# Three of eight low-part subtractions moved from GpSimd to VectorE, and all sums of squares placed behind the last copy, in the input stage of a two-layer encoder step

## The chip, the cores and the metric

The kernel runs on one core of one Trainium2 chip. The metric is the device time of one execution in microseconds (us); lower is better. The core has five engines with a queue each, all in program order: PE (TensorE, matrix products), DVE (VectorE), ACT (ScalarE), POOL (GpSimd) and SP (SyncE, which here only issues DMAs). They synchronise with semaphores.

## What is computed

Two token streams, 512 prompt tokens and 32 sample tokens, go through two layers. The parts of a layer that matter here are the first lines of it:

```python
def rms_norm(x, g):
    xf = x.astype(jnp.float32)
    y = xf * lax.rsqrt(jnp.mean(xf * xf, axis=-1, keepdims=True) + EPS)
    return (y * g.astype(jnp.float32)).astype(x.dtype)

def trunk_layer(x, ...):
    h = rms_norm(x, norm1)
    a_q, a_k, a_v, b_q, b_k, b_v, i_q, i_k, i_w = split_cols(h @ w_in, PROJ_SPLITS)
    ...
    x = x + jnp.concatenate([o_a, o_b], axis=-1) @ w_out
    f, conv_new = conv_ffn(rms_norm(x, norm2), conv_state, w_up, conv_w, conv_b, w_down)
    return x + f, ...
```

The model width is 1024, so the transposed activations are eight tiles of 128 rows by 544 tokens. Everything is float32.

## The kernel before

**Products in three parts.** A float32 product is made of three faster ones. Each operand is split into a high part, which is the value rounded by a copy to the type fp32r, and a low part, which is the value less its high part. PE adds up high by high (L1177), low activation by high weight (L1178) and high activation by low weight (L1181). So each of the eight activation tiles needs a high part `h_hi` and a low part `h_lo`, and so does each weight block `w_hi`, `w_lo`.

**The input stage.** The input arrives as `x_nat` in four DMAs of two tiles each. For each tile j from 0 to 7:

1. PE transposes it into one of two PSUM tiles `a_ps` (L1131 for the prompt, L1132 for the sample tokens). From the third tile on it waits for `pro_free`, the count of tiles that DVE has copied out.
2. DVE copies it to `x_t` (L1476 and L1477) and counts up `pro_free`.
3. ACT multiplies it by the norm's gain into a buffer (L623) and rounds that into `h_hi` (L625, the function `x_high`). The buffer is `prob` for even tiles and `nraw` for odd ones, so ACT may begin tile j only when the low part of tile j-2 has been made. It also waits for `pro_free`. It then counts up `xg_done`.
4. POOL subtracts, `h_lo` is the buffer less `h_hi` (L641, the function `x_low`), and counts up `x_split`.

**The sum of squares.** The norm's scale is applied after the products, so it is needed only when they leave PSUM. DVE adds the squares of the eight tiles into `sq` (the function `squares`, L631 to L635): one multiplication for tile 0, a multiplication and an addition for each other tile, 15 instructions in all. The constant `EARLY = 3` places those of tiles 0, 1 and 2 each behind the tile's own copy, and those of tiles 3 to 7 (ten instructions) behind the copy of tile 7:

```python
for i in ([j] if j < EARLY else range(EARLY, KT) if j == KT - 1 else []):
    squares(dve, i)
```

The last one counts up `sqx_done`. PE waits for it with the step ("R", 1), which adds the squares over the partitions by a product with ones (L1210); the scale `rstd` follows on DVE and ACT (L1464, L922, L924, L1488, L1490, L1493).

**The order around it.** PE's list in layer 0 is: eight transposes, the product called ik (72 columns wide, eight tiles of six matmuls), the product iq 0 (128 wide), the step R, the product iq 1, then small transposes and the indexer's products (L1256), which need the scaled ik and iq 0. PE starts tile j of ik when `h_lo` of tile j is there.

**Weights.** Each product has a weight block, numbered in the order of use: 0 is ik, 1 is iq 0, 2 is iq 1, 3 is iq 2. There are two buffers of each kind. SP loads a block into `raw`, ACT rounds it to `w_hi` (L888) once the product two blocks back is finished, and POOL subtracts to make `w_lo` (L1691). A product waits for its `w_lo`. In the list of POOL stand the low parts of tiles 0 and 1, block 0, the low parts of tiles 2 to 7, block 1, block 2, block 3 and so on. SP may load block n when the `w_lo` of block n-2 is made.

Layer 1 and the second norm of each layer use `x_high`, `x_low` and `squares` too, in other places of the lists.

Of the kernel before, what the change touches and what calls it, by code (L numbers as in the profile page):

```python
# [30 lines left out]
F32 = mybir.dt.float32  # L31
F32R = mybir.dt.float32r
BF16 = mybir.dt.bfloat16
ALU = mybir.AluOpType
# [10 lines left out]
KT = DM // P  # L45
# [10 lines left out]
OUTSIDE = -3.0e38  # L56
TAKEN = -3.35e38
TAKEN_MAX = -3.2e38
EARLY = 3
AHEAD = KT - 2  # L60
X_CHUNKS = 4
LINE = 640
# [243 lines left out]
def trunk(nc, io, out):  # L306
# [31 lines left out]
    with ctx:  # L338
# [88 lines left out]
        def ev(name, keys, by=1):  # L427
            return Events(sem(name), keys, by)
# [12 lines left out]
        vcache_in = {k: ev("vcache_in_" + k, ["v"], 16) for k in "ab"}  # L441
        x_keys = of_layers(lambda st: st[0] == "X")
        x_order = [(l, st) for l, st in steps if st[0] == "X"]
        x_split = ev("x_split", x_keys)
        x_new = ev("x_new", [("wo", m) for m in range(KT)] + [("wd", m) for m in range(3 * KT)])
        xg_done = ev("xg_done", x_keys)
        norms = [("R", 1)] + [(k, 0) for k in ("bq", "bk")] + [(k, p) for p in range(1, PAIRS) for k in ("bq", "bk")] + [("R", 2)]
# [189 lines left out]
            if j == KT - 1:  # L637
                dve.sem_inc(sqx_done.sem, 1)

        def x_low(pool, j):  # L640
            pool.tensor_tensor(h_lo[:, j, :], prob_f(j), h_hi[:, j, :].bitcast(F32), ALU.subtract).then_inc(x_split.sem, 1)  # L641

        def freed(eng, l, key):
            eng.sem_inc(g_free[slot_of[(l, key)]].sem, 1)  # L644
# [225 lines left out]
        def _(act):  # L870
# [8 lines left out]
            for l, st in steps:  # L879
# [9 lines left out]
                elif k == "X":  # L889
# [12 lines left out]
                        act.wait_ge(g_full.sem, g_full.at(l, ("G", "bk", PAIRS - 1)))  # L902

                    if i >= 2:
                        act.wait_ge(x_split.sem, x_split.at(*x_order[i - 2]))
                    x_high(act, which, j)
                elif k == "S":
                    act.wait_ge(e_done.sem, e_done.at(l, ("E", st[1], st[2])))
# [209 lines left out]
        def _(pe):  # L1118
# [15 lines left out]
            for l, st in steps:  # L1134
# [18 lines left out]
                if k == "G":  # L1153
# [6 lines left out]
                    for j in range(st[3] * kt // 2, (st[3] + 1) * kt // 2):  # L1160
                        xh, xl = h_hi[:, j, :], h_lo[:, j, :]

                        if kind == "ik":
                            pe.wait_ge(x_split.sem, x_split.at(l, ("X", 1, j)))
                        if (kind, i) == ("ua", 0):
                            pe.wait_ge(x_split.sem, x_split.at(l, ("X", 2, j)))
                        if kind == "wd":
                            xh, xl = act_hi[:, j, :], act_lo[:, j, :]
                            if i % KT == 0:
                                pe.wait_ge(a_lo.sem, a_lo.at(l, sum(PARTS[:i // KT]) + j))  # L1170
                        if kind == "wo":
                            xh, xl = o_high(j), act_hi[:, j, :]
                            if i < 2:
                                pe.wait_ge(o_split.sem, o_split.at(l, j))
                        for a in range(2):
                            mov = slice(a * HALF, (a + 1) * HALF)
                            pe.matmul(g[0:c, a, 0:HALF], w_hi[:, s, j, 0:c], xh[:, mov], start=(j == 0), stop=False)  # L1177
                            pe.matmul(g[0:c, a, 0:HALF], w_hi[:, s, j, 0:c], xl[:, mov], start=False, stop=False)  # L1178
                        for a in range(2):
                            mov = slice(a * HALF, (a + 1) * HALF)  # L1180
                            mm = pe.matmul(g[0:c, a, 0:HALF], w_lo[:, s, j, 0:c], xh[:, mov], start=False, stop=(j == kt - 1))  # L1181
# [232 lines left out]
        def _(dve):  # L1414
# [13 lines left out]
            for l, st in steps:  # L1428
# [40 lines left out]
                elif k == "X":  # L1469
                    if st == ("X", 2, 0):  # L1470
                        dve.wait_ge(g_full.sem, g_full.at(l, ("N", "bk", PAIRS - 1)))
                    if st[1] == 1 and l == 0:

                        j = st[2]
                        dve.wait_ge(pro_full, j + 2)
                        dve.tensor_copy(x_t[:, j, 0:SEQ], a_pair[j % 2][:, 0, :])  # L1476
                        dve.tensor_copy(x_t[:, j, SEQ:TOK], a_pair[j % 2][:, 1, 0:DEC])  # L1477
                        dve.drain()
                        dve.sem_inc(pro_free, 1)
                        for i in ([j] if j < EARLY else range(EARLY, KT) if j == KT - 1 else []):  # L1480
                            squares(dve, i)
                        continue
                    if st == ("X", 1, 0):
                        dve.wait_ge(r_full.sem, r_full.last(l, ("R", 2)))
# [197 lines left out]
        @block.gpsimd  # L1682
        def _(pool):
            for l, st in steps:
                k = st[0]
                if k == "C":
                    n = st[1]
                    kt, c = unit_shape(n % NU)
                    pool.wait_ge(hi_done, n + 1)
                    s = n % SPLIT  # L1690
                    pool.tensor_tensor(w_lo[:, s, 0:kt, 0:c], raw[:, n % RAW, 0:kt, 0:c], w_hi[:, s, 0:kt, 0:c].bitcast(F32), ALU.subtract).then_inc(lo_done, 1)  # L1691
                elif k == "X":
                    pool.wait_ge(xg_done.sem, xg_done.at(l, st))
                    x_low(pool, st[2])
                elif k == "AP":
                    h = st[1]
                    for j in (1, 2):
                        o, w = ZB[j][0], SPLIT_W[j]
                        pool.wait_ge(s_hi.sem, s_hi.at(l, (h, j)))
                        pool.tensor_tensor(sp_lo[:, o:o + w], work[:, o:o + w], sp_hi[:, o:o + w].bitcast(F32), ALU.subtract).then_inc(s_lo.sem, 1)  # L1700
                elif k == "BR":
                    pool.wait_ge(b_rcp.sem, b_rcp.at(l, st[1]))
                    for i in (2 * st[1], 2 * st[1] + 1):
                        w = b_width(btiles[i])
                        pool.tensor_scalar(prob[:, i % 4, 0:w], prob[:, i % 4, 0:w], stat[:, i % 4, 3:4], 1.0, ALU.mult, ALU.mult).then_inc(b_nrm.sem, 1)  # L1705
# [44 lines left out]
```

## Time and profile before

| | us |
|---|---|
| median of 3 runs | 1671.88 |
| lowest and highest run | 1667.29, 1673.32 |
| the profiled execution | 1668.8 |
| its span, first to last instruction | 1667.0 |
| PE busy in it | 1585.5 (95%) |
| DVE, ACT, POOL busy | 956.7, 689.5, 628.6 |
| sum of squares begins, ends (layer 0) | 12.58, 40.23 |

A row of a timeline gives the start and the length of an instruction in us from the span's start, then the engine, the line of the kernel, the operation, and what it writes and reads. Behind it, in brackets, stands how long the engine was idle before and what ended that. "x4" means that four instructions of a kind are merged into a row; some matmul records are missing from the trace, so that counts of PE may be low.

### The profile page before, as it was taken

The page shows a single profiled execution, that of the slowest core. Times are in us where ns is not written, and L with a number is a line of the kernel's source. Part 1 is how long each engine was busy: PE and PEld are TensorE (multiplying, and loading weights), DVE is VectorE, ACT ScalarE, POOL GpSimd, SP SyncE. Part 2 cuts the span into 40 slices and gives each one's busy share as a digit, 9 for nine tenths or more (in the row PEclk, how much of TensorE's full clock was granted, in tenths as well). Part 3 has the DMA queues.
Part 4 walks back from the last instruction along what each step waited for, and adds up shares of the span by engine and source line. Part 5 has one row for each costly group of instructions (what it writes and reads, how often), then busy time and mean ns, then how long its engine had stood idle before and what let it go on. Part 6 is the DMA issues. An engine that isn't in the chain of part 4 may idle for free.

```text
span 1667.0 us, 29832 instructions
## 1 busy us (share of the span) xinstructions
PE 1585.5 (95%) x11762; PEld 1464.6 (88%) x11762; DVE 956.7 (57%) x1748; ACT 689.5 (41%) x1312; POOL 628.6 (38%) x346
## 2 busy tenths in 40 slices
PE   6999998888999999999999999988799999999998
PEld 5788886767999999999987888876699999999998
DVE  6657757754666346516757667666365651662461
ACT  4334554553354234314433354545434431442342
POOL 5223322323634344443552333223274444343432
PEclk9999999999999999999999999999899999999999
DMA  6323120221233323233233322111122323333223
GB/s 189 83 83 94 52 58 26 56 75 34 81 89 90 88 79 93 84 89 89 78 89 108 91 62 58 39 45 45 53 77 80 90 85 89 89 89 89 79 87 95
DMA packets 242178, 131.43 MB, mean 79 GB/s; under 512 B 10302, under 2 KB 236590, under 8 KB 242038
## 3 DMA queue, kind: packets, MB, share of 16 engines
q1 hardware_dynamic: 242038, 129.52, 27.2%
q8 instruction: 93, 1.52, 0.4%
q14 instruction: 47, 0.39, 0.1%
HBM read 117.59 MB, written 11.62 MB: 78 GB/s over the span
## 4 chain that ended last, share of the span: by engine, by line
PE 74%; DVE 12%; ACT 6%; issue 2%; DVEq 2%; POOL 2%; ACTq 1%; DMA 0%; SPq 0%
PE g_ps L1177 14%; PE g_ps L1178 13%; PE g_ps L1181 13%; PE a_ps L1178 7%; PE a_ps L1181 7%; PE a_ps L1177 7%; PE a_ps L1256 1%; DVE score L738 1%; ACT work L981 1%; PE a_ps L1270 1%; PE a_ps L692 1%; POOL w_lo L1691 1%; DVE top L735 1%; ACT w_hi L888 1%; PE a_ps L1377 1%
## 5 line engine op out<-in xcount | busy, mean ns | idle before, releaser
L1691 POOL TENSOR_TENSOR w_lo<-raw,w_hi 128x1024 fp32r<-128x1024 f32 (+2 forms) x210 | 504.4, 2402 | 716.9 <-ACT w_hi L888 716.5
L1177 PE MATMUL g_ps<-h_hi,w_hi 128*128 128x272 f32 (+1 forms) x1616 | 452.3, 297 | 8.1 <-DVEq L1572 2.9
L1178 PE MATMUL g_ps<-h_lo,w_hi 128*128 128x272 f32 (+1 forms) x1616 | 440.4, 291 | 0.0
L888 ACT ACTIVATE w_hi<-raw 128x1024 fp32r<-128x1024 f32 (+2 forms) x210 | 217.3, 1035 | 454.7 <-PE g_ps L1181 319.0
L1181 PE MATMUL g_ps<-h_hi,w_lo 128*128 128x272 f32 (+1 forms) x1616 | 337.4, 290 | 0.0
L1177 PEld LDWEIGHTS g_ps<-h_hi,w_hi 128*128 128x128 f32 (+1 forms) x1616 | 307.2, 190 | 22.4 <-issue 11.3
L1178 PEld LDWEIGHTS g_ps<-h_lo,w_hi 128*128 128x128 f32 (+1 forms) x1616 | 307.0, 190 | 1.4 <-issue 0.5
L1581 DVE SCALAR_TENSOR_TENSOR wts<-work,par,wts 128x546 f32<-128x546 f32 x176 | 201.1, 1143 | 100.0 <-ACT wts L1070 92.5
L1181 PEld LDWEIGHTS g_ps<-h_hi,w_lo 128*128 128x128 f32 (+1 forms) x1616 | 254.7, 189 | 0.0
L1177 PE MATMUL a_ps<-h_hi,w_hi 128*128 128x272 f32 x720 | 194.6, 288 | 0.0
L1178 PE MATMUL a_ps<-h_lo,w_hi 128*128 128x272 f32 x720 | 194.3, 289 | 0.0
L1181 PE MATMUL a_ps<-h_hi,w_lo 128*128 128x272 f32 x720 | 149.2, 288 | 0.0
L1178 PEld LDWEIGHTS a_ps<-h_lo,w_hi 128*128 128x128 f32 x720 | 135.5, 188 | 0.0
L1177 PEld LDWEIGHTS a_ps<-h_hi,w_hi 128*128 128x128 f32 x720 | 135.5, 188 | 0.0
L1181 PEld LDWEIGHTS a_ps<-h_hi,w_lo 128*128 128x128 f32 x720 | 112.6, 188 | 0.0
L1177 PE MATMUL g_ps<-act_hi,w_hi 128*128 128x272 f32 x364 | 99.2, 290 | 5.2 <-DVEq L1594 3.7
L1070 ACT ACTIVATE wts<-work,par 128x546 f32<-128x546 f32 x88 | 74.4, 845 | 61.2 <-DVEq L644 60.2
L1178 PE MATMUL g_ps<-act_lo,w_hi 128*128 128x272 f32 x364 | 98.2, 289 | 0.0
L1177 PE MATMUL a_ps<-act_hi,w_hi 128*128 128x272 f32 x340 | 92.2, 289 | 0.9 <-POOL w_lo L1691 0.9
L1705 POOL TENSOR_SCALAR prob<-prob,stat 128x128 f32<-128x128 f32 (+4 forms) x68 | 35.2, 530 | 150.2 <-DVE stat L1674 150.2
L1558 DVE TENSOR_TENSOR x_t<-x_t,g_ps 128x544 f32<-128x544 f32 x41 | 29.6, 721 | 108.5 <-PE g_ps L1181 107.8
L1178 PE MATMUL a_ps<-act_lo,w_hi 128*128 128x272 f32 x340 | 91.7, 289 | 0.0
(236 smaller groups left out, 2782.1 us busy)
## 6 DMA issues: line engine op xcount, KB each, us to landing
raw<-in_w_up SPq DMA_DIRECT2D x88, 512.0 KB, 3.8
raw<-in_w_in SPq DMA_DIRECT2D x56, 512.0 KB, 3.8
raw<-in_w_down SPq DMA_DIRECT2D x32, 512.0 KB, 3.7
raw<-in_w_out SPq DMA_DIRECT2D x16, 512.0 KB, 3.8
raw<-in_w_down SPq DMA_DIRECT2D x16, 384.0 KB, 3.6
x_nat<-in_x_prompt SPq DMA_DIRECT2D x4, 512.0 KB, 6.7
strip<-bias_line SPq DMA_DIRECT2D x8, 256.0 KB
out_p_av<-v_nat SPq DMA_DIRECT2D x4, 512.0 KB, 5.5
```

The costliest lines, as they stand in the source:

```text
L692: mm = pe.matmul(a_ps[3][d, c * P:SEQ], v_nat[:, c, p * P + e * HD:p * P + (e + 1) * HD], pair_weights(w, e, c), start=(c == 0), stop=(c = ...
L735: dve.max(top8[0:n, i, :], s)
L738: dve.match_replace(s, top8[0:n, i, :], s, TAKEN)
L888: act.activation(w_hi[:, n % SPLIT, 0:kt, 0:c], raw[:, n % RAW, 0:kt, 0:c], ACT.Copy).then_inc(hi_done, 1)
L1070: act.activation(cbuf[kind], ubuf[kind][:, 2:U], ACT.Identity, bias=par[:, 3, col:col + 1], scale=par[:, 2, col:col + 1]).then_inc(c_tap.s ...
L1177: pe.matmul(g[0:c, a, 0:HALF], w_hi[:, s, j, 0:c], xh[:, mov], start=(j == 0), stop=False)
L1178: pe.matmul(g[0:c, a, 0:HALF], w_hi[:, s, j, 0:c], xl[:, mov], start=False, stop=False)
L1181: mm = pe.matmul(g[0:c, a, 0:HALF], w_lo[:, s, j, 0:c], xh[:, mov], start=False, stop=(j == kt - 1))
L1558: dve.tensor_tensor(halves(x_t[:, m, :]), halves(x_t[:, m, :]), g, ALU.add)
L1581: dve.scalar_tensor_tensor(c, u[:, tap:tap + U - 2], par[:, tap, col:col + 1], c, ALU.mult, ALU.add)
L1691: pool.tensor_tensor(w_lo[:, s, 0:kt, 0:c], raw[:, n % RAW, 0:kt, 0:c], w_hi[:, s, 0:kt, 0:c].bitcast(F32), ALU.subtract).then_inc(lo_done, 1)
L1705: pool.tensor_scalar(prob[:, i % 4, 0:w], prob[:, i % 4, 0:w], stat[:, i % 4, 3:4], 1.0, ALU.mult, ALU.mult).then_inc(b_nrm.sem, 1)
```

## The change

The constant `EARLY` goes and a set `BY_VECTOR` names the tiles 1, 3 and 5 of layer 0's first norm. Their `x_low` is done by DVE, behind the copy of the next tile, and counts a semaphore of its own, `x_split_v`; POOL skips them. ACT (for tile j+2, which reuses the buffer) and PE (in the product ik) wait for whichever of the two semaphores the tile has. All 15 instructions of the squares stand behind the copy of tile 7. Layer 1 and the second norms are as before.

```diff
-EARLY = 3
+BY_VECTOR = {(0, ("X", 1, j)) for j in (1, 3, 5)}
...
-        x_split = ev("x_split", x_keys)
+        x_split = ev("x_split", {l: [st for st in x_keys[l] if (l, st) not in BY_VECTOR] for l in range(DEPTH)})
+        x_split_v = ev("x_split_v", {l: [st for st in x_keys[l] if (l, st) in BY_VECTOR] for l in range(DEPTH)})
...
+        def split_done(eng, l, key):
+            done = x_split_v if (l, key) in BY_VECTOR else x_split
+            eng.wait_ge(done.sem, done.at(l, key))
...
-                        act.wait_ge(x_split.sem, x_split.at(*x_order[i - 2]))
+                        split_done(act, *x_order[i - 2])
...
-                            pe.wait_ge(x_split.sem, x_split.at(l, ("X", 1, j)))
+                            split_done(pe, l, ("X", 1, j))
...
-                        for i in ([j] if j < EARLY else range(EARLY, KT) if j == KT - 1 else []):
-                            squares(dve, i)
+                        if (0, ("X", 1, j - 1)) in BY_VECTOR:
+                            dve.wait_ge(xg_done.sem, xg_done.at(l, ("X", 1, j - 1)))
+                            x_low(dve, j - 1, x_split_v)
+                        if j == KT - 1:
+                            for i in range(KT):
+                                squares(dve, i)
...
+                    if (l, st) in BY_VECTOR:
+                        continue
                     pool.wait_ge(xg_done.sem, xg_done.at(l, st))
-                    x_low(pool, st[2])
+                    x_low(pool, st[2], x_split)
```

The first place is DVE's list at the copy of tile 2 (the rows with `a_ps0`) and of tile 3 (`a_ps1`). Before:

```order
L1476 COPY x_t<-a_ps0 128x512 [waits pro_full]
L1477 COPY x_t<-a_ps0 128x32
L633 TENSOR_TENSOR sq<-x_t 128x544
L635 TENSOR_TENSOR sq<-sq 128x544
L1476 COPY x_t<-a_ps1 128x512 [waits pro_full]
L1477 COPY x_t<-a_ps1 128x32
```

and now:

```order
L1481 COPY x_t<-a_ps0 128x512 [waits pro_full]
L1482 COPY x_t<-a_ps0 128x32
L642 TENSOR_TENSOR h_lo<-nraw,h_hi 128x544 [waits xg_done]
L1481 COPY x_t<-a_ps1 128x512 [waits pro_full]
L1482 COPY x_t<-a_ps1 128x32
```

The squares of tile 2 have gone from between the copies, and the low part of tile 1, with a wait for ACT, stands there; the same is added between the copies of tiles 4 and 5 and of tiles 6 and 7.

The second place is DVE's list behind the copy of the last tile, up to the scale (L1464, L1469). Before, it holds the squares of five tiles:

```order
L1476 COPY x_t<-a_ps1 128x512 [waits pro_full]
L1477 COPY x_t<-a_ps1 128x32
L633 TENSOR_TENSOR sq<-x_t 128x544
L635 TENSOR_TENSOR sq<-sq 128x544
L633 TENSOR_TENSOR sq<-x_t 128x544
```

and now those of eight, of which the first rows are:

```order
L1481 COPY x_t<-a_ps1 128x512 [waits pro_full]
L1482 COPY x_t<-a_ps1 128x32
L632 TENSOR_TENSOR sq<-x_t 128x544
L634 TENSOR_TENSOR sq<-x_t 128x544
L636 TENSOR_TENSOR sq<-sq 128x544
L634 TENSOR_TENSOR sq<-x_t 128x544
```

Ten instructions between the last copy and the scale have become fifteen.

The third place is POOL's list from block 0 of the weights to the blocks 1 and later. Before:

```order
L1691 TENSOR_TENSOR w_lo<-raw,w_hi 128x8x72 [waits hi_done]
L641 TENSOR_TENSOR h_lo<-prob,h_hi 128x544 [waits xg_done]
L641 TENSOR_TENSOR h_lo<-nraw,h_hi 128x544 [waits xg_done]
L641 TENSOR_TENSOR h_lo<-prob,h_hi 128x544 [waits xg_done]
L641 TENSOR_TENSOR h_lo<-nraw,h_hi 128x544 [waits xg_done]
L641 TENSOR_TENSOR h_lo<-prob,h_hi 128x544 [waits xg_done]
L641 TENSOR_TENSOR h_lo<-nraw,h_hi 128x544 [waits xg_done]
L1691 TENSOR_TENSOR w_lo<-raw,w_hi 128x1024 [waits hi_done] x12
```

and now:

```order
L1700 TENSOR_TENSOR w_lo<-raw,w_hi 128x8x72 [waits hi_done]
L642 TENSOR_TENSOR h_lo<-prob,h_hi 128x544 [waits xg_done] x3
L642 TENSOR_TENSOR h_lo<-nraw,h_hi 128x544 [waits xg_done]
L1700 TENSOR_TENSOR w_lo<-raw,w_hi 128x1024 [waits hi_done] x12
```

Six low parts between block 0 and block 1 have become four: tiles 2, 4, 6 and 7.

## Rows read from the trace of the kernel before

**Rows 1.** Head of the page: span, and busy time of PE
```profile
span 1667.0 us, 29832 instructions
...
PE 1585.5 (95%) x11762; PEld 1464.6 (88%) x11762; DVE 956.7 (57%) x1748; ACT 689.5 (41%) x1312; POOL 628.6 (38%) x346
```

**Rows 2.** Chain that ended last, in order of time: start, us, what
```profile
48.30 1.97 DMA iks_t<-ik_t
50.35 1.93 PE a_ps L1256 x8
```

**Rows 3.** Timeline of DVE: copies of tiles 3 and 7, squares behind them
```profile
19.49 0.69 DVE L1476 COPY x_t<-a_ps 128x512 f32<-128x512 f32 x1
...
24.94 0.18 DVE L1477 COPY x_t<-a_ps 128x32 f32<-128x32 f32 x1
...
25.24 1.71 DVE L633 TENSOR_TENSOR sq<-x_t 128x544 f32<-128x544 f32 x1
...
28.84 1.73 DVE L633 TENSOR_TENSOR sq<-x_t 128x544 f32<-128x544 f32 x1
30.65 2.73 DVE L635 TENSOR_TENSOR sq<-sq 128x544 f32<-128x544 f32 x1
33.46 2.76 DVE L633 TENSOR_TENSOR sq<-x_t 128x544 f32<-128x544 f32 x1
...
37.10 0.72 DVE L633 TENSOR_TENSOR sq<-x_t 128x544 f32<-128x544 f32 x1
37.90 0.73 DVE L635 TENSOR_TENSOR sq<-sq 128x544 f32<-128x544 f32 x1
```

**Rows 4.** Timeline of POOL: block 0, low parts of tiles 2, 5, 7, blocks 1 to 3
```profile
18.80 1.88 POOL L1691 TENSOR_TENSOR w_lo<-raw,w_hi 128x576 fp32r<-128x576 f32 x1
...
20.65 1.35 POOL L641 TENSOR_TENSOR h_lo<-prob,h_hi 128x544 fp32r<-128x544 f32 x1
...
25.00 1.36 POOL L641 TENSOR_TENSOR h_lo<-nraw,h_hi 128x544 fp32r<-128x544 f32 x1
...
28.14 1.85 POOL L641 TENSOR_TENSOR h_lo<-nraw,h_hi 128x544 fp32r<-128x544 f32 x1
29.95 5.69 POOL L1691 TENSOR_TENSOR w_lo<-raw,w_hi 128x1024 fp32r<-128x1024 f32 x2
40.38 2.38 POOL L1691 TENSOR_TENSOR w_lo<-raw,w_hi 128x1024 fp32r<-128x1024 f32 x1 [4.74 <-ACT w_hi L888]
```

**Rows 5.** Timeline of ACT: tiles 1 and 2, tiles 4 and 5, block 3
```profile
15.91 0.66 ACT L625 ACTIVATE h_hi<-nraw 128x544 fp32r<-128x544 f32 x1
...
17.13 0.75 ACT L623 ACTIVATE prob<-x_t,gains 128x544 f32<-128x544 f32 x1
...
22.09 0.75 ACT L623 ACTIVATE prob<-x_t,gains 128x544 f32<-128x544 f32 x1 [0.28 <-POOL h_lo L641]
...
23.47 0.73 ACT L623 ACTIVATE nraw<-x_t,gains 128x544 f32<-128x544 f32 x1
...
39.25 1.06 ACT L888 ACTIVATE w_hi<-raw 128x1024 fp32r<-128x1024 f32 x1 [6.38 <-PE g_ps L1181]
```

**Rows 6.** Timeline of PE: ik begins and ends, iq 0 begins, R
```profile
24.22 0.50 PE L1177 MATMUL g_ps<-h_hi,w_hi 128*72 128x272 f32 x1
...
31.30 0.41 PE L1181 MATMUL g_ps<-h_hi,w_lo 128*72 128x272 f32 x2
32.86 0.39 PE L1177 MATMUL g_ps<-h_hi,w_hi 128*128 128x272 f32 x1 [1.14 <-POOL w_lo L1691]
...
40.31 1.18 PE L1210 MATMUL a_ps<-sq,cf 128*128 128x272 f32 x4 [1.16 <-DVEq L636]
```

**Rows 7.** Windows: stretch, us, busy of PE, PEld, DVE, ACT, POOL, granted clock, DMA
```profile
49.20:50.30 1.10, 0.00 (x0) 0.00 (x0) 0.68 (x2) 0.58 (x4) 1.10 (x1) 1.00 0.34 71
50.30:54.30 4.00, 3.94 (x17) 2.90 (x18) 1.88 (x4) 1.53 (x4) 0.80 (x1) 0.59 0.57 141
```

**Rows 8.** Tile sq: instructions of PE on it, ns min/median/max
```profile
L1216 PE MATMUL g_ps<-sq,cf x64: 392/393/793, 241.2 to 1157.9; 128*128 128x272 f32 x64
```

More of the change, by code:

```diff
@@ L638, in squares, with x_low @@
                 dve.sem_inc(sqx_done.sem, 1)
-        def x_low(pool, j):
-            pool.tensor_tensor(h_lo[:, j, :], prob_f(j), h_hi[:, j, :].bitcast(F32), ALU.subtract).then_inc(x_split.sem, 1)
+        def x_low(eng, j, done):
+            eng.tensor_tensor(h_lo[:, j, :], prob_f(j), h_hi[:, j, :].bitcast(F32), ALU.subtract).then_inc(done.sem, 1)
+        def split_done(eng, l, key):
+            done = x_split_v if (l, key) in BY_VECTOR else x_split
+            eng.wait_ge(done.sem, done.at(l, key))
         def freed(eng, l, key):
```

## The prediction

> **What bounds the kernel now.** I read the head of the page first. PE is busy 1585.5 us of a span of 1667.0 [rows 1], so the kernel is bound by PE except where PE waits in its own order, and a change to the first 50 us can be worth only what moves the point from which PE runs through. The chain that ended last says which point that is. In the input stage it runs along DVE's squares into PE's step R at 40.31 [rows 6], from there over the scale and a DMA of the scaled ik to the indexer's first product at 50.35, and then along PE [rows 2]. Everything behind R hangs on R: PE takes its list in order, and DVE makes the scale only from it. So I read the timelines with one question, when does R start, and what did PE do before it. PE ends iq 0 at about 39.15 and then waits 1.16 us for the last square [rows 6]. So DVE's squares, not PE, set R already, but by 1.16 us only.
>
> **What sets the length of the squares.** One such instruction takes 0.73 us and the next starts 0.80 us after it (37.10 and 37.90) when POOL is idle [rows 3]. While POOL works they take 1.71, 1.73 (twice), 2.73 and 2.76 [rows 3], and each of these ends 0.58 to 0.59 us after a POOL instruction: 26.36 and 26.95, 29.99 and 30.57, 35.64 and 36.22 [rows 3, 4]. POOL's own low part takes 1.35 alone and 1.85 beside squares [rows 4]. So the two take turns: for each POOL instruction that meets the squares, one DVE instruction is held. Its excess over 0.80 is about 1.0 us beside a low part of a tile (1.71 + 0.09 of gap - 0.80) and 2.0 us beside a weight block (2.76 + 0.08 - 0.80). Copies out of PSUM are not held: the one at 19.49, amid POOL's block 0, keeps its 0.69 [rows 3, 4].
>
> **Before, as a check of this sum.** The last copy ends at 25.12 and the squares start at 25.24 [rows 3]. Ten instructions are 8.0 us; five are held, by the low parts of tiles 5, 6 and 7 (3 x 1.0) and blocks 1 and 2 (2 x 2.0), 7.0 us. 25.24 + 15.0 = 40.24, and R started at 40.31.
>
> **The change, part by part: the copies.** Removed from between the copies are five instructions, which before held back the copy of tile 3 to 19.49 [rows 3]. Added are three low parts on DVE, each with a wait for ACT, and the copies of tiles 3, 5 and 7 are queued behind them; for those copies wait PE's next transposes and ACT's next tile. I walk it. ACT has `h_hi` of tile 1 at 16.57 [rows 5], since nothing ahead of it changes; DVE makes the low part to about 17.4 and the copy of tile 3 to 18.3. ACT takes a tile every 1.38 us (22.09, 23.47) [rows 5] if nothing is missing, beginning tile 2 at 17.13 as before [rows 5]: tile 3 is rounded at 20.0; tile 4 waits for POOL's low part of tile 2 (18.7 + 1.35), so it begins at 20.14. DVE's low part of tile 3 comes at 20.0 to 20.75 (it meets the end of that POOL instruction), the copy of tile 5 to 21.6. ACT: tile 5 from 21.7 to 23.16. DVE: low part of 5 to 23.93, copy of tile 7 to 24.82. So the last copy ends 0.3 us earlier than 25.12, and not more, because the copies now wait for ACT in a ring: copy, ACT, low part on DVE, next copy. The squares start at 24.92.
>
> **PE and POOL.** The transposes of tile 7 end at about 23.3 and ik starts 0.95 us earlier than 24.22 [rows 6]. It ran 7.5 us (24.22 to 31.71) [rows 6], so it ends at 30.7. ACT finishes tile 7 at 26.38; POOL takes it at 26.6 to 27.9, and block 1, with a turn of DVE before it (28.44 + 2.24), to 30.7, where it was 32.8 (29.95 and half of 5.69) [rows 4]. So iq 0 starts at about 30.8 instead of 32.86 [rows 6] and ends at about 37.0. That is the gain: PE comes to R 2.1 us earlier. It is worth nothing unless R can start.
>
> **The squares.** Now 15 instructions from 24.92, 12.0 us. Held by POOL: the low parts of tiles 6 and 7 (2 x 1.0; that of tile 5 has gone), blocks 1 and 2 (2 x 2.0), and a new one. Block 3 is rounded by ACT as soon as iq 0 is finished, which was at 39.25 [rows 5], and its `w_lo` stood at 40.38, just behind the squares [rows 4]. Now iq 0 ends at 37.0, the block is on POOL at 38.1, and the squares without it last until 42.9, so it meets them: another 2.0. Sum: 24.92 + 12.0 + 8.0 = 44.9, R at 45.0 instead of 40.31. **R comes 4.7 us later**: five more instructions 4.0, start -0.3, tile 5 -1.0, block 3 +2.0. PE waits about 8 us before R, where it waited 1.16.
>
> The SBUF — State Buffer page of the Trainium skill ("SBUF: two separate sides") states that VectorE with two inputs in SBUF and GpSimd lock each other out for whole instructions. The rows agree on the turns, but not on all of it: by that rule the held instruction would start when POOL ends and last its full 0.73, where the rows show 0.58; five held ones would then cost 0.75 us more.
>
> **What the idle time costs PE.** After a stretch of 1.10 us with no matmul (and small transposes before it) the granted clock in the next 4 us is 0.59, where it is 1.00 otherwise, between its two levels of 1.2 and 2.4 GHz, and the eight matmuls of L1256 take 1.93 us in it [rows 2, 7]. An idle stretch of 8 us will do that too. R's four matmuls then stand on the chain at the low clock: 1.18 us [rows 6] becomes at most 2.4, since a matmul of the same shape on `sq` has 393 ns as its median and 793 as its maximum [rows 8]. Bounds 0 and 1.2; I take **1.0**, near the upper end, since the wait is seven times the one that brought the clock down there. The product iq 1 behind R is slower too, but the chain goes by the scale and the DMA, beside it, and PE idled 1.1 us before 50.35 [rows 7]; what it loses beyond that slack is 0 to 1.2 us, bounded by ik, which took 7.5 us for as many matmuls as iq 0 did in 6.3 (32.86 to 39.15) [rows 6]. On the other side the slow stretch at 50.3 to 54.3 may go (a mean clock of 0.59 is 0.82 of 4.00 us at half speed, 1.6 us lost [rows 7]), since PE will have less of a gap before it: 0 to -1.6. I take zero for the two together and keep both ends.
>
> The page TensorE: Matmul & The Clock Gate of the Trainium skill ("What's actually happening") says that the throttled level is the default and sustained activity releases it. The row on the clock agrees; that rule makes R at the low clock certain rather than likely, a cost of 1.2 and not of 1.0.
>
> **Elsewhere.** Layer 1 and the second norms have the same instructions in the same order; only semaphore counts differ, which costs nothing. SP's queue is not passed: its load of block 3 waits for `w_lo` of block 1 and comes 2 us earlier, before block 3 is needed. Behind 50 us PE, DVE and ACT keep their distances, so that nothing takes up the delay.
>
> **The sum.** 4.7 + 1.0 = +5.7 us. On the profiled execution of 1668.8 us that is 1674.5. The median of the runs shown is 3.1 above it, so I forecast 1671.9 + 5.7, rounded to 1677.5. A measurement of this kernel can tell about 0.5%, 8.4 us, from no change, so this counts as the same.
>
> **The rivals.**
> - **Block 3 misses the squares**, or the idle time costs no clock. If POOL's block 3 doesn't meet a square, the shift is 2.7; with the clock intact it is 4.7 or 2.7. For it: a small shift in ACT would do. Against it: the squares end 4.8 us behind the moment it comes. With the give-back of the later slow stretch such mixes give 1673 to 1676. Chance 0.17.
> - **The turns don't hold DVE back**, because POOL yields instead. Then 15 instructions end at 24.92 + 12.0 = 36.9, R starts when iq 0 ends, at 37.0, 3.3 us earlier: 1668.6. Against it speak all five held instructions of before. Chance 0.07.
> - **The ring runs slow, and the kernel ends slower.** Each of the three low parts on DVE can be held by a POOL instruction that came just before it: block 0 (1.88), tile 2 and tile 4 (1.35 each) [rows 4]. In my walk only one of them is brushed. If all three are held in full the last copy, and with it the squares, come up to 4.6 us later, and every wait for ACT behind them too; with 4.7 and the full 1.2 and 1.2 for the clock that is 11.7, 1683.6. It is slower by over 0.5% from a delay of the last copy of some 1.3 us with the clock at its full price, or of 2.7 with mine. For it: DVE and POOL are both released by ACT's tiles within half a microsecond of each other. Against it: POOL gets tile j at the moment ACT begins tile j+1, so it is done (1.35) before ACT is (1.38), by a hair. Chance 0.10.
> - **Nothing moves**, since a difference of 5 us is hidden by something later that PE waits for anyway: 1672. Chance 0.06.
>
> **How the numbers follow.** My case has 0.60 and gives 1675.9 to 1679 with the ends of the clock terms. The range reaches to the neighbours on both sides and to half of the slow ring: 1670 to 1682; what is left out is the case without turns and the far half of the ring. Slower by over 0.5% (above 1680.2) is the ring and the worst of my own case: 0.10. Faster by over 0.5% (below 1663.5) has no mechanism at all, the best case is 3.3 us; 0.02 for what I don't see. Same: 0.88.
>
> **What would show it.** Right: the last copy ends near 24.8; iq 0 starts near 30.8; 15 squares with five of them long (two of 1.7, three of 2.7), the last of these beside block 3 near 38 to 41; PE idle 8 us before L1210, which starts near 45.0; the first L1256 5 to 6.5 us later than 50.35. Wrong: squares of 0.73 beside POOL; a last copy after 26; a POOL instruction for block 3 behind the last square; or a start of R as forecast with a span that doesn't show it.

## The result, and the profile after

The changed kernel takes 1676.74 us in the median of 6 runs (1672.57 to 1680.67), the kernel before, run between them, 1671.34. The ratio is 1.0036 with a 95% interval of 1.0020 to 1.0052: 6.0 us slower, and within the 0.5% that the prediction called the same. The profiled execution has a span of 1670.8 us.

The rows of the timelines that answer to [rows 3] to [rows 6] follow; a row gives start and length, and in brackets the idle time before and what ended it. DVE of the changed kernel, with the first copy, the low part of tile 5, the end of the last copy, and the squares:

```profile
11.28 0.69 DVE L1481 COPY x_t<-a_ps 128x512 f32<-128x512 f32 x1 [2.50 <-PE a_ps L1137]
...
22.51 0.72 DVE L642 TENSOR_TENSOR h_lo<-nraw,h_hi 128x544 fp32r<-128x544 f32 x1 [0.67 <-ACT h_hi L626]
...
23.75 0.18 DVE L1482 COPY x_t<-a_ps 128x32 f32<-128x32 f32 x1
24.06 0.73 DVE L632 TENSOR_TENSOR sq<-x_t 128x544 f32<-128x544 f32 x1
24.86 1.73 DVE L634 TENSOR_TENSOR sq<-x_t 128x544 f32<-128x544 f32 x1
...
28.47 2.77 DVE L634 TENSOR_TENSOR sq<-x_t 128x544 f32<-128x544 f32 x1
...
32.12 2.76 DVE L634 TENSOR_TENSOR sq<-x_t 128x544 f32<-128x544 f32 x1
...
38.95 2.70 DVE L634 TENSOR_TENSOR sq<-x_t 128x544 f32<-128x544 f32 x1
...
42.95 0.73 DVE L634 TENSOR_TENSOR sq<-x_t 128x544 f32<-128x544 f32 x1 [0.50 <-issue]
43.75 0.72 DVE L636 TENSOR_TENSOR sq<-sq 128x544 f32<-128x544 f32 x1
```

ACT, the first step of tiles 4 and 5:

```profile
19.64 0.75 ACT L624 ACTIVATE prob<-x_t,gains 128x544 f32<-128x544 f32 x1 [0.16 <-POOL h_lo L642]
...
21.02 0.73 ACT L624 ACTIVATE nraw<-x_t,gains 128x544 f32<-128x544 f32 x1
```

POOL, low part of tile 6 and weight blocks 1, 2 and 3:

```profile
24.19 1.82 POOL L642 TENSOR_TENSOR h_lo<-prob,h_hi 128x544 fp32r<-128x544 f32 x1 [1.65 <-ACT h_hi L626]
...
27.78 2.88 POOL L1700 TENSOR_TENSOR w_lo<-raw,w_hi 128x1024 fp32r<-128x1024 f32 x1
31.90 2.39 POOL L1700 TENSOR_TENSOR w_lo<-raw,w_hi 128x1024 fp32r<-128x1024 f32 x1 [1.25 <-ACT w_hi L893]
38.23 2.84 POOL L1700 TENSOR_TENSOR w_lo<-raw,w_hi 128x1024 fp32r<-128x1024 f32 x1 [3.94 <-ACT w_hi L893]
```

PE, with iq 0, R, and the indexer's first product:

```profile
30.71 0.39 PE L1182 MATMUL g_ps<-h_hi,w_hi 128*128 128x272 f32 x1
```

```profile
44.56 2.18 PE L1215 MATMUL a_ps<-sq,cf 128*128 128x272 f32 x4 [7.56 <-DVEq L637]
...
55.58 1.35 PE L1261 MATMUL a_ps<-ik_t,q_t 64*128 64x256 f32 x8 [1.20 <-DMA iks_t<-ik_t]
```

Of the 15 squares five are held, two for 1.73 us and three for 2.7 to 2.8, and each ends about 0.6 us behind one of POOL's instructions; the last of them, at 38.95, ends at 41.65 behind block 3, which POOL finished at 41.07. PE, done with iq 0 at 37.0, waits 7.56 us for the last square, and the four matmuls of R then take 2.18 us where they took 1.18 [rows 6].

The first instruction that has its input data doesn't start at the same moment in each execution: DVE's first copy, which started at 11.67 us in the profile before, begins at 11.28 here, and in the thirteen profiles of this document between 10.15 and 12.29. So I compare distances from that first copy. R stood at 40.31 - 11.67 = 28.6 behind it and now stands at 44.56 - 11.28 = 33.3: **4.6 us later**. The indexer's first product was at 38.7 (50.35 [rows 2]) and is at 44.3, 5.6 later. Then 1.6 us of it come back. Busy time and granted clock (third number from the end) by window:

```profile
37.00:45.00 8.00, 0.44 (x2) 0.44 (x2) 6.61 (x7) 1.06 (x1) 2.84 (x1) 0.74 0.29 77
45.00:49.00 4.00, 4.00 (x20) 3.52 (x20) 0.79 (x2) 1.30 (x2) 0.00 (x0) 0.67 0.00 0
49.00:53.00 4.00, 4.00 (x34) 4.00 (x33) 3.42 (x6) 0.01 (x1) 0.00 (x0) 1.00 0.00 0
53.00:57.00 4.00, 2.38 (x18) 1.45 (x17) 2.17 (x4) 2.40 (x8) 2.35 (x1) 1.00 0.18 41
```

The clock is down beside R, at 0.67 in the mean of 45 to 49, and full from 49 on. The kernel before had a slow stretch between 50.3 and 54.3 (0.59 in its mean [rows 7]), and the eight matmuls of L1256, now L1261, took 1.93 us in it and take 1.35 here. Behind it I compare one row of DVE, in the kernel before and in the changed one:

```profile
59.67 0.36 DVE L1611 TENSOR_SCALAR score<-prob,iw_nat 32x288 f32<-32x288 f32 x1
```

```profile
63.33 0.36 DVE L1620 TENSOR_SCALAR score<-prob,iw_nat 32x288 f32<-32x288 f32 x1
```

It stands 48.0 us behind the first copy before and 52.1 now, 4.1 later. On the clock of the two profiles, where the changed kernel's first copy is 0.4 earlier, that is 3.7, and the spans end 3.8 apart.

### The profile page after: what moved, and what is told of

It is laid out like the page before. It is cut to its first block, busy times and chain, and to the rows that moved or that the text cites. A ratio compares the mean times of both kernels' runs of the same rounds, so it can differ in the third digit from the quotient of the medians.

```text
span 1670.8 us, 29832 instructions
## 1 busy us (share of the span) xinstructions
PE 1585.0 (95%) x11762; PEld 1465.6 (88%) x11762; DVE 961.3 (58%) x1751; ACT 689.6 (41%) x1312; POOL 623.4 (37%) x343
## 3 DMA queue, kind: packets, MB, share of 16 engines
q1 hardware_dynamic: 242038, 129.52, 26.9%
## 4 chain that ended last, share of the span: by engine, by line
PE 73%; DVE 12%; ACT 7%; issue 2%; DVEq 2%; POOL 2%; ACTq 1%; DMA 0%; SPq 0%
PE g_ps L1182 14%; PE g_ps L1183 13%; PE g_ps L1186 13%; PE a_ps L1183 7%; PE a_ps L1182 7%; PE a_ps L1186 7%; POOL w_lo L1700 1%; DVE score L743 1%; PE a_ps L1261 1%; ACT work L986 1%; PE a_ps L1275 1%; PE a_ps L697 1%; ACT w_hi L893 1%; DVE top L740 1%; DVE prob L1676 1%
```

## The experiments

The question is which part of the change moves R, whether R's start sets the time, and whether the step of block 3 and the price of the idle time are what they were taken for. All starts in this table are in us behind DVE's first copy; "wait" is PE's idle time before R, "R" the length of its four matmuls, "indexer" the first L1256, "at 60" the row of DVE just shown (59.67 in the profile before), "time" the median less that of the kernel before in the same set of runs.

| kernel | R starts | wait | R | indexer | at 60 | time | ratio, 95% interval |
|---|---|---|---|---|---|---|---|
| before | 28.6 | 1.2 | 1.18 | 38.7 | 48.0 | | |
| changed | 33.3 | 7.6 | 2.18 | 44.3 | 52.1 | +5.4 | 1.0036 (1.0020 to 1.0052) |
| changed, again | 33.6 | 7.8 | 2.18 | 44.6 | 52.4 | +6.4 | 1.0032 (1.0014 to 1.0049) |
| squares late only | 30.2 | 2.1 | 1.88 | 40.9 | 48.7 | +3.1 | 1.0021 (1.0009 to 1.0033) |
| low parts on DVE only | 31.1 | 1.9 | 1.18 | 41.1 | 48.9 | +6.5 | 1.0035 (1.0020 to 1.0049) |
| the same, again | 31.1 | 2.0 | 1.19 | 41.2 | 48.9 | +2.3 | 1.0022 (1.0006 to 1.0037) |
| changed, block 3 waits | 31.4 | 5.7 | 2.18 | 42.7 | 50.5 | +4.6 | 1.0028 (1.0015 to 1.0041) |
| changed, PE kept busy | 33.4 | 0.7 | 1.18 | 43.4 | 52.7 | +5.7 | 1.0034 (1.0020 to 1.0049) |
| before, one more square | 29.4 | 2.0 | 1.19 | 39.8 | 47.6 | +0.7 | 1.0006 (0.9993 to 1.0020) |
| before, three more | 33.0 | 5.5 | 2.18 | 44.7 | 52.5 | +5.0 | 1.0032 (1.0016 to 1.0049) |
| changed, squares on ACT | 26.1 | 0.4 | 1.18 | 36.1 | 45.4 | +0.5 | 1.0003 (0.9989 to 1.0017) |
| before, squares on ACT | 26.3 | | 1.08 | 36.9 | 47.6 | -0.6 | 0.9989 (0.9973 to 1.0006) |
| late squares on ACT, low parts on POOL | 26.2 | 0.5 | 1.18 | 36.7 | 47.3 | +1.0 | 0.9995 (0.9977 to 1.0012) |

**The two halves apart.** First the squares alone:

```diff
-BY_VECTOR = {(0, ("X", 1, j)) for j in (1, 3, 5)}
+BY_VECTOR = set()
```

> The change's second half alone: all fifteen squares behind the last copy, the low parts of all eight tiles on POOL as before. Theory (R is set by the squares; each POOL instruction that meets them holds one back, 1.0 us for a tile's low part, 2.0 us for a weight block): without squares between them the copies run at PE's pace, the last one ends near 21.5, the squares run from there, 12 us and five to seven held ones (low parts of tiles 4 to 7, blocks 1, 2 and probably 3), so R (L1215) starts between 41.5 and 43.5, which is 1.2 to 3.2 us later than in the kernel before and 1 to 3 us earlier than in the changed one. Rival (it is the low parts on DVE and their waits that cost, the late squares are harmless): R starts at 40.3 or earlier.

The last copy ended at 20.8, and R started 30.2 behind the first copy, 1.6 later than before and 3.1 earlier than in the changed kernel (41.23 on the clock of that execution, just under the range named, since its first copy was 0.66 us earlier). The squares' end and block 3, DVE, then POOL, then PE:

```profile
20.63 0.18 DVE L1482 COPY x_t<-a_ps 128x32 f32<-128x32 f32 x1
...
40.41 0.73 DVE L636 TENSOR_TENSOR sq<-sq 128x544 f32<-128x544 f32 x1
```

```profile
28.50 5.66 POOL L1700 TENSOR_TENSOR w_lo<-raw,w_hi 128x1024 fp32r<-128x1024 f32 x2
40.41 2.94 POOL L1700 TENSOR_TENSOR w_lo<-raw,w_hi 128x1024 fp32r<-128x1024 f32 x1 [6.25 <-ACT w_hi L893]
```

```profile
41.23 1.88 PE L1215 MATMUL a_ps<-sq,cf 128*128 128x272 f32 x4 [2.05 <-DVEq L637]
```

Block 3 came to POOL as the last square started, so nothing was held by it: the last 0.73 us are a whole square.

Then the low parts alone, with the squares as before the change:

```diff
-                        if j == KT - 1:
-                            for i in range(KT):
-                                squares(dve, i)
+                        for i in ([j] if j < 3 else range(3, KT) if j == KT - 1 else []):
+                            squares(dve, i)
```

> The change's first half alone: the low parts of tiles 1, 3 and 5 on DVE, the squares of tiles 0 to 2 between the copies as before (those of tile 2 behind the low part of tile 1). Theory: the ring of copy, ACT and low part is delayed by the squares between the copies, the last copy ends near 27.0, two us later than before, but only ten squares follow, with the low parts of tiles 6 and 7 and blocks 1 and 2 holding four (6.0 us): R at 41.1, or 43.1 if block 3 meets them too. Rival (the five extra squares behind the last copy are all of the loss): R at 40.3 or earlier and a time as before.

R came 31.1 behind the first copy, where I had expected 29.4 (41.1 on the clock of the profile before), or 31.4 if block 3 held a square. It is near the second figure without its reason: block 3 came at 42.23, 0.1 us behind the start of the last square, and held none. Four squares behind the last copy were held, as expected, but that copy ended 16.4 us behind the first one instead of 15.3, and DVE stood idle for 0.47 us near the end of the squares. The squares of tile 2 still stand ahead of the copy of tile 3, now behind a low part that waits for ACT, and hold that copy to 21.48, and the last one ends at 28.25 (in this profile the first copy is at 11.84):

```profile
17.71 1.92 DVE L634 TENSOR_TENSOR sq<-x_t 128x544 f32<-128x544 f32 x1
19.71 1.70 DVE L636 TENSOR_TENSOR sq<-sq 128x544 f32<-128x544 f32 x1
21.48 0.69 DVE L1481 COPY x_t<-a_ps 128x512 f32<-128x512 f32 x1
...
28.07 0.18 DVE L1482 COPY x_t<-a_ps 128x32 f32<-128x32 f32 x1
...
42.13 0.72 DVE L636 TENSOR_TENSOR sq<-sq 128x544 f32<-128x544 f32 x1
```

So each half alone moves R later, by 1.6 and by 2.5 us, and together by 4.6; only together do they make a square meet block 3. The median of this kernel, +6.5, did not fit 2.5 us, so I ran it again.

> e2_vector_only once more, since its median lay 6 us above before although R was only 2.5 us late. Theory: R stands 31.1 behind the first copy again, and the excess lies behind 100 us in where the clock falls, so a slower execution, if one is profiled, shows the same first 60 us. Rival: the first 60 us differ from execution to execution by microseconds.

R stood at 31.1 again, and the median was 2.3 us above before: the medians of two sets of twelve runs of one kernel lay 3.4 us apart. Both profiled executions were among the quickest of their sets (spans of 1667.9 and 1667.3), so where the others lose their time was not seen, and the second half of what I expected of this run stays open. "At 60" both halves alone are only 0.7 and 0.9 us behind before, because the slow stretch of before isn't in them; their medians lie further off than that.

**Block 3.** In the next kernel, the changed one with one more wait, POOL holds block 3 back until the last square is done:

```diff
                     pool.wait_ge(hi_done, n + 1)
+                    if n == 3:
+                        pool.wait_ge(sqx_done.sem, sqx_done.at(0, ("R", 1)))
```

> The changed kernel, and POOL waits for the last square before it makes the low part of weight block 3, which is not needed before 56 us. It takes away one held square and nothing else. Theory: the long square near 39 becomes one of 0.73, R starts 2.0 us earlier (42.6 instead of 44.56), PE's wait before it shrinks from 7.6 to 5.6 us, and the time by 2 us. Rival (the time is set elsewhere, the excess of the held squares is not additive): R within 0.5 us of 44.56, or R earlier with no square changed.

```profile
31.17 2.92 DVE L634 TENSOR_TENSOR sq<-x_t 128x544 f32<-128x544 f32 x1
...
37.37 0.72 DVE L636 TENSOR_TENSOR sq<-sq 128x544 f32<-128x544 f32 x1
38.17 0.73 DVE L634 TENSOR_TENSOR sq<-x_t 128x544 f32<-128x544 f32 x1
...
40.98 0.73 DVE L636 TENSOR_TENSOR sq<-sq 128x544 f32<-128x544 f32 x1
```

```profile
31.12 2.40 POOL L1702 TENSOR_TENSOR w_lo<-raw,w_hi 128x1024 fp32r<-128x1024 f32 x1 [1.41 <-ACT w_hi L893]
41.88 2.35 POOL L1702 TENSOR_TENSOR w_lo<-raw,w_hi 128x1024 fp32r<-128x1024 f32 x1 [8.37 <-DVEq L637]
```

No square behind that of 31.17 is long, and R comes at 31.4 instead of 33.3, 1.8 us earlier: the hold is real and is worth what it was taken for. (In absolute time R is at 41.79, since the first copy is at 10.35.) The time follows by 0.8 us in the medians, less than the runs can resolve.

The step can also be made in the kernel before, by more instructions ahead of the last square and no other change (`more` is 1 in one kernel and 3 in the other):

```diff
                 dve.tensor_tensor(part, x_t[:, j, :], x_t[:, j, :], ALU.mult)
                 dve.drain()
+                for _ in range(more if j == KT - 1 else 0):
+                    dve.tensor_tensor(part, x_t[:, j, :], x_t[:, j, :], ALU.mult)
+                    dve.drain()
```

> The same with one more instruction instead of three. The squares then end at about 41.0, and block 3 comes to POOL at 40.4 amid the last of them, so that POOL waits and no square is held. Theory: R 0.8 us later (29.4 behind the first copy), no step, the time about 1 us above before. Rival (block 3 holds a square as soon as it touches them): R 2.8 later.

> The kernel before with three more instructions of DVE ahead of the last square (the multiplication of tile 7 again, same result), so 13 behind the last copy. Nothing else differs, PE ends iq 0 where it did. Theory (2.0 us are added as a step, as soon as the squares last until POOL has weight block 3, which was at 40.38, just behind them): three times 0.8 and one held square, R 4.4 us later, 33.0 behind the first copy, and the time nearly that of the changed kernel, 4 to 6 us above before. Rival (no step, the delay is the instructions alone): R 2.4 us later, 31.0.

With one more, DVE and POOL at the end of the squares:

```profile
39.79 0.72 DVE L638 TENSOR_TENSOR sq<-sq 128x544 f32<-128x544 f32 x1
```

```profile
39.86 2.87 POOL L1694 TENSOR_TENSOR w_lo<-raw,w_hi 128x1024 fp32r<-128x1024 f32 x1 [4.74 <-ACT w_hi L891]
```

With three more:

```profile
37.99 4.31 DVE L636 TENSOR_TENSOR sq<-x_t 128x544 f32<-128x544 f32 x3
42.38 0.73 DVE L638 TENSOR_TENSOR sq<-sq 128x544 f32<-128x544 f32 x1
```

```profile
38.87 2.85 POOL L1694 TENSOR_TENSOR w_lo<-raw,w_hi 128x1024 fp32r<-128x1024 f32 x1 [4.74 <-ACT w_hi L891]
```

```profile
43.19 2.18 PE L1213 MATMUL a_ps<-sq,cf 128*128 128x272 f32 x4 [5.54 <-DVEq L639]
```

Both fell where they were expected, to a tenth: one more instruction costs 0.8 us (R at 29.4, POOL waiting behind the last square and taking 2.87 us for it), three cost 4.4 (R at 33.0; the three take 4.31 us, where free ones take 2.3). And with R where the changed kernel has it, the row "at 60" and the time are where the changed kernel has them, at 52.5 and 5.0 us above before, although all else in the input stage is as before. So a later R is enough for such a loss; nothing else of the change is needed.

**The idle time.** Here PE works through its wait in the changed kernel, with extra matmuls whose results R overwrites:

```diff
+                        else:
+                            pe.wait_ge(lo_done, 3)
+                            for i in range(56):
+                                pe.matmul(a_ps[i % 2][:, 0:HALF], w_hi[:, 0, i % KT, :], h_hi[:, i % KT, 0:HALF], start=True, stop=True)
```

> The changed kernel with 56 extra matmuls (128 x 272, results overwritten by R) in PE's wait before R, about 7 us of work. Theory: R starts when it did (44.6), its four matmuls take 1.2 us instead of 2.18, the indexer's first product follows R by 10.0 us instead of 11.0, so 1.0 us is won there. What happens at the small gap before the indexer, where the kernel before had a slow stretch and the changed one had none, is open: if the gap before it decides, it comes back in part (up to +1.6 us). Rival (the long R row is not the clock): R keeps 2.2 us.

```profile
44.48 1.18 PE L1219 MATMUL a_ps<-sq,cf 128*128 128x272 f32 x4 [0.66 <-DVEq L637]
...
54.50 2.50 PE L1265 MATMUL a_ps<-ik_t,q_t 64*128 64x256 f32 x8 [1.20 <-DMA iks_t<-ik_t]
```

R took 1.18 us, so its 2.18 was the clock, and the indexer followed R by 10.0 us instead of 11.0. But its eight matmuls now took 2.50 us instead of 1.35, so the microsecond was lost again at the next gap (the granted clock was 0.73 from 55 to 60 us, where it is 1.00 in the changed kernel), as time was lost there in the kernel before. "At 60" the kernel is no earlier than the changed one (52.7 against 52.1 and 52.4), and the time didn't move (+5.7).

**A free R.** If R is what costs, then with R free the change should bring the 2 us by which PE comes to it earlier. The multiplications of tiles 2 to 7 go to ACT, behind its block 1:

```diff
+                    if n == 1:
+                        for i in range(SQA, KT):
+                            act.activation(sqa_buf[i - SQA], x_t[:, i, :], ACT.Square).then_inc(sqa_done, 1)
...
+            dve.wait_ge(sqa_done, j - SQA + 1)
+            dve.tensor_tensor(total, total, sqa_buf[j - SQA], ALU.add)
...
-                                squares(dve, i)
+                                (squares if i < SQA else add_square)(dve, i)
```

> The changed kernel with the multiplications of tiles 2 to 7 given to ACT, behind its rounding of weight block 1, into buffers that are free there; DVE keeps nine of its fifteen instructions behind the last copy. Theory (PE arrives at R early through the change, and only the squares keep R from starting): counted from DVE's first copy the last copy comes at 12.7, nine squares are 7.2 us, held ones 6.0 (low parts of tiles 6 and 7, blocks 1 and 2), so R at 26.0, where PE ends iq 0 (25.7). Before R stood at 28.6 and in the changed kernel at 33.3. R is 2.6 us earlier than before, the time some 2 to 4 us below before and 7 to 9 below the changed kernel. Rival (what the low parts on DVE win is lost again behind R): R early and a time as before.

> The kernel before with the multiplications of tiles 3 to 7 given to ACT in the same way; DVE has five instructions instead of ten behind the last copy. Theory: R is then set by PE alone, which ends iq 0 1.16 us before R started, so R comes 1.2 us earlier (27.5 from the first copy) and the time by about 1 us, and no more. Rival (the squares cost more than PE's wait before R shows): over 2 us.

> As e4_act_squares, but the low parts of all eight tiles stay on POOL. It shows what the low parts on DVE bring once R is free. Theory: iq 0 starts 20.4 us behind the first copy as in e1_late_only, where it is 19.4 in the changed kernel, so R comes at 26.7, 1.0 later than in e4_act_squares and 1.9 earlier than before. Rival (with R free it is the same who makes the low parts): as e4_act_squares within 0.3 us.

For the changed kernel R came at 26.1, as expected, with PE waiting 0.4 us, but the time did not: I had expected 2 to 4 us below before, and the rival, R early and a time as before, is what came. For the kernel before it came at 26.3, 1.2 us earlier than I had said, and without the low parts on DVE at 26.2, so that the change wins next to nothing even then: 0.1 us where I had expected 0.6 to 1.0, again the rival. (In the two kernels with late squares R still waits 0.4 to 0.5 us for DVE; in the kernel before with the squares on ACT it waits for PE alone.) What I had left out of these expectations is that turns cost POOL as well. Low parts and blocks on POOL in the kernel before with the squares on ACT:

```profile
25.55 1.38 POOL L652 TENSOR_TENSOR h_lo<-prob,h_hi 128x544 fp32r<-128x544 f32 x1 [0.27 <-ACT h_hi L628]
26.93 1.38 POOL L652 TENSOR_TENSOR h_lo<-nraw,h_hi 128x544 fp32r<-128x544 f32 x1
28.27 2.42 POOL L1705 TENSOR_TENSOR w_lo<-raw,w_hi 128x1024 fp32r<-128x1024 f32 x1
```

They take 1.38 and 2.42 us, where [rows 4] has 1.85 for tile 7 and half of 5.69 for a block, so block 1 is ready 1.0 us earlier, counted from the first copy, and iq 0 starts and ends earlier by itself.

And none of the three is measurably faster than the kernel before, though R and the indexer come 1.8 to 2.5 us earlier. In the last two most of it goes at once. PE, in the three kernels in turn, at the indexer's first product:

```profile
48.43 1.73 PE L1275 MATMUL a_ps<-ik_t,q_t 64*128 64x256 f32 x8 [1.20 <-DMA iks_t<-ik_t]
```

```profile
36.86 1.08 PE L1224 MATMUL a_ps<-sq,cf 128*128 128x272 f32 x4
...
47.48 2.50 PE L1270 MATMUL a_ps<-ik_t,q_t 64*128 64x256 f32 x8 [1.22 <-DMA iks_t<-ik_t]
```

```profile
47.38 2.51 PE L1275 MATMUL a_ps<-ik_t,q_t 64*128 64x256 f32 x8 [1.20 <-DMA iks_t<-ik_t]
```

It takes 1.7 to 2.5 us at a reduced clock, against 1.93 before and 1.35 in the changed kernel. "At 60" the second and third kernel are only 0.4 and 0.7 us ahead of before, and the first is 2.6 ahead. More goes later. Granted clock between 270 and 420 us, in the kernel before and in the one with the changed input stage and the squares on ACT:

```profile
270.00:420.00 150.00, 130.62 (x869) 106.15 (x868) 86.73 (x218) 71.93 (x176) 47.97 (x48) 0.92 0.17 51
```

```profile
270.00:420.00 150.00, 129.27 (x846) 105.97 (x849) 83.73 (x217) 71.07 (x176) 46.12 (x47) 0.90 0.17 51
```

At 268 us that profile is 1.7 us ahead of the one before, at 405 it is 1.5 behind, and the mean clock in between is 0.90 against 0.92. Two hundredths of 150 us are 3 us. It is not the early start that brings this: of the thirteen profiles six lose 2.4 to 3.9 us against before between these two points, and in four of the six R is later than before (squares late only, block 3 waits, one more square, three more). Three lose 3.4 us between 1000 and 1200 us (one more square, PE kept busy, before with squares on ACT). The two kernels that were profiled twice, the changed one and the one with only the low parts on DVE, lose no more than 0.2 us at either place, but these four profiles were the quickest or second quickest of their sets. Whether such a loss belongs to the kernel or to the execution stays open.

**The changed kernel again.**

> The changed kernel once more, unedited, beside the others. Theory: R stands 33.3 us behind the first copy again, the time is 5.5 to 6.5 us above before in the median, and what differs from execution to execution lies behind 100 us, in where the clock falls. Rival: the distance of R from the first copy differs by over 0.3 us.

The median is 1676.86, 6.4 above before. R stands at 33.6, 0.3 later than in the first profile. Here POOL's block 3 began at 38.04, 0.01 us ahead of a square, took the 2.34 us that it takes alone, and held that square (38.05, 2.91 us); four instructions follow it, where three follow the held one in the first profile.

## Why the prediction was right

**Forecast and result.** The time of 1677.5 was forecast, in a range of 1670 to 1682, and 1676.7 measured; +5.7 us against +5.4, or +6.0 by the ratio. It was counted as the same with 0.88, and is.

**What bounds.** That the squares set R and R sets everything behind it was the first step. The kernel with three more squares shows it for a later R, without anything else of the change. For an earlier R it isn't shown: the three kernels with squares on ACT had R 2.3 to 2.5 us earlier and were not measurably faster.

**The copies.** Forecast 24.82 for the end of the last copy with the first one at 11.67, which is 13.15 behind it; measured 23.93 - 11.28 = 12.65. Half of the ring is there: DVE is idle for 1.57, 0.97 and 0.67 us before its three low parts, each time waiting for ACT. The other half isn't. In the walk ACT's tile 5 waits for the copy of tile 5 (21.7); in the trace it starts at 21.02, right behind ACT's tile 4, 0.3 us earlier than in the walk if counted from the first copy, and what ACT waits for is POOL's low part of tile 2, before tile 4 (19.64, and in the same way before tile 6 at 22.64). So POOL and ACT set the pace through the buffer of the even tiles, not the copies. The remaining 0.2 us came from the last low part and copy, which took 1.42 us together and not 1.66: the copy starts 0.65 us behind the start of the low part. None of the low parts was held, each took 0.72 or 0.73, though each begins only 0.03 to 0.04 us before the end of a low part on POOL. So the rival of the slow ring is out, by a small margin, and the five profiles with the changed input stage all show the same.

**PE's gain.** iq 0 was forecast at 30.8 and started at 30.71, 0.3 us later than forecast if counted from the first copy; it ended at 37.0, as forecast, 1.8 us earlier than before in the same count, and that was worth nothing. The figure is right by two errors that cancel. ik began at 22.31, 0.6 us earlier than forecast in the same count, but took 8.4 us and not 7.5: its matmuls follow each other every 0.23 us at the lower clock up to 26.9 and every 0.13 behind that, and with the earlier start more of them fell in the slow part. It ended at 30.67. And POOL's block 1, for which the walk took 2.24 us (a length that no row shows), took 2.88 and ended at 30.66, because POOL came to it 0.3 us earlier than in the walk.

**The squares.** Five held ones, two short and three long, the last by block 3: all as forecast, also their excess (1.73 and 2.7 to 2.8). The low part of tile 6 held the second square, not the first, because the squares began before it. The half microsecond won at the copies went to a gap of 0.50 us before the 14th instruction (42.95, "issue"), which I didn't forecast and can't explain. That R came out to a tenth is luck to this extent. A gap of 0.47 to 0.50 us stands before the 14th of the 15 squares, wherever that is in time, in all six profiles in which DVE makes low parts and all squares, and in none of the others. R: 33.3 forecast, 33.3 measured. The sum of parts (five instructions, less one held by tile 5, plus one by block 3) is borne out singly by the kernel in which block 3 waits (1.8 of the 2.0) and by the two with more squares (0.8 and 4.4).

**The rivals on this.** Turns that don't hold DVE back, and a block 3 that misses, both fall with the row at 38.95; an idle time that costs no clock falls with R's 2.18 us, and a time that doesn't move with the 6.0 us.

**The idle time.** 1.0 us was taken for R at the low clock, and R took 1.00 longer, not the 1.2 of the upper bound. The two terms that I set against each other as zero came out at their favourable ends, in this profile. iq 1 cost the chain nothing: DVE scales its product at 53.98 without a wait for PE. And the slow stretch of before was gone, 1.6 us given back. So from the first copy to the row "at 60" the loss is 4.1 us (4.6 and 1.0, less 1.6, before rounding; 4.4 in the second profile of the changed kernel) and not 5.7. The first term isn't free in general: with three more squares DVE waited for iq 1,

```profile
53.26 0.72 DVE L1522 SCALAR_TENSOR_TENSOR q_t<-a_ps,rstd 128x544 f32<-128x544 f32 x1 [0.87 <-PE a_ps L1184]
```

and the indexer followed R by 11.7 us where it is 11.0 in the changed kernel.

The medians say 5.4 to 6.4, so some 1 to 2 us of them lie outside of what the profiles of the changed kernel show, and that the sum of 5.7 hit them is in part luck. There are two candidates, and neither is shown. Both profiles of the changed kernel are the quickest executions of their sets (the first at a mean granted clock of 0.984, while the longest of its set, 1680.67, had 0.978). And there is only one profile of the kernel before, so whether its slow stretch at 50.3 us stands in all of its executions isn't known; in the kernel with one more square, which differs by one instruction, it is missing. That the clock can give and take such amounts by itself is suggested by the low parts on DVE, 6.5 and 2.3 us above before in two sets of runs with the same first 60 us.

## What to carry to other kernels

An engine off the critical path may still hold the one step that everything waits for. Before moving work onto it, find the wait that releases that step, and count every instruction in front of it, together with those of the other engine that it must take turns with; an added instruction can pull in a further turn, as here one cost 0.8 us and three cost 4.4 instead of 2.4. What the first engine wins by being earlier (here 1.8 us for PE) is worth nothing until that wait moves too. Where an instruction stands in the trace, counted from the first one that has its data, shows a difference of a microsecond in a stage that the medians can't resolve. It doesn't show what that difference is worth at the end: here R 2.3 to 2.5 us earlier brought nothing that could be measured.

## What the runs showed of the hardware

- The turns of DVE and POOL cost both sides. A low part on POOL takes 1.35 us alone and 1.85 beside squares, a block 2.4 and 2.85; a square 0.73, 1.73 or 2.76. SBUF — State Buffer of the Trainium skill ("SBUF: two separate sides") says that of a VectorE instruction with two SBUF inputs and a GpSimd instruction, whichever starts first gets the shared pair of ports for the whole instruction and the other fully blocks. The runs agree, with one difference: a held square ends 0.57 to 0.59 us behind POOL's instruction, not its own 0.73.
- Whether a square is held depends on who comes first: with one more square POOL arrived at 39.86, 0.07 us behind the start of the last one, and it was POOL that waited; in the second profile of the changed kernel POOL came 0.01 us ahead of a square, and the square was held.
- The granted clock differs from execution to execution of one kernel. Among the executions of the kernel before that ran beside the experiments, 95 in all, the times run from 1665.65 to 1678.08 with a standard deviation of 2.8 us, and 0.001 of mean granted clock goes with about 1.5 us (the slope of a straight line fitted to the 95).
- Behind an idle time of PE of 5.5 to 7.8 us (four profiles of three kernels) R took 2.18 us; behind one of 1.9 to 2.1 us it took 1.18 to 1.19 in three profiles and 1.88 in one. Where R was early or PE kept busy (four profiles), the clock was reduced at the indexer's first product instead, which then took 1.73 to 2.51 us and not 1.35.
